# Start addresses of the moving operands relative to the weights in a two-layer decoder trunk

### What is the reference?

```python
def hybrid_layer(x, ...):
    h = rms_norm(x, g_mix_pre)
    proj = h @ w_in          # q/kv latents, rotary key, SWA q k v, SB q k v, 3 gates of 1024
    ...
    o_a = mla_branch(c_q, c_kv, k_rope, positions, g_q_lat, g_kv_lat, w_uq, w_ukv) @ w_o_mla
    o_b = swa_branch(q_swa, k_swa, v_swa, positions, swa_sinks) @ w_o_swa
    o_c = stick_breaking_branch(q_sb, k_sb, v_sb) @ w_o_sb
    ...
    mixed = gates[:, :, 0] * o_a + gates[:, :, 1] * o_b + gates[:, :, 2] * o_c
    x = x + rms_norm(mixed @ w_out, g_mix_post)
    h = rms_norm(x, g_mlp_pre)
    u = jnp.square(jax.nn.relu(h @ w_up))
    return x + rms_norm(u @ w_down, g_mlp_post)
```

### What was edited?

Only `place` offsets change; no instruction, size or order does. The weights (`w_hi`, `w_lo`, `cst`, and the side buffers `side_hi`, `side_lo`) stay at multiples of 512 bytes. Modulo 512 the moving operands now start at: `h_hi` 64, `h_lo` 128, `u_hi0` 32, `u_lo0` 256, `u_hi1` and `mix_hi` 352, `u_lo1` and `mix_lo` 128 (the region `r2` itself now starts at 256). `o_hi0`, `o_lo0` stay at 0. The small attention operands in `r2` and `r3` move with their regions, by 256 and by 128 modulo 512, and so does `x` (128), with `o_hi1` and `o_lo1` on it.

```diff
@@ -181,7 +181,10 @@
         trig = place("trig", [P, TRIG], F32)
         b_less = place("b_less", [P, DEPTH * KT], F32)
         at[0] += -at[0] % ROW
-        h_hi, h_lo = (place(n, [P, KT, SEQ], F32R) for n in ("h_hi", "h_lo"))
+        h = at[0]
+        h_hi = place("h_hi", [P, KT, SEQ], F32R, h + 64)
+        h_lo = place("h_lo", [P, KT, SEQ], F32R, h + 16384 + 128)
+        at[0] += 2 * 16384 + 512
         ring = at[0]
         raw = place("raw", [P, RING, CH], F32)
         w_lo = place("w_lo", [P, RING, CH], F32R, ring)
@@ -200,19 +203,19 @@
             return b_less[:, col:col + 1]
 
         r1 = at[0]
-        at[0] += 49152
+        at[0] += 49152 + 256
         o_hi = [place("o_hi0", [P, PAIRS, SEQ], F32R, r1)]
         o_lo = [place("o_lo0", [P, PAIRS, SEQ], F32R, r1 + 8192)]
         side_raw = place("side_raw", [P, 2, CH], F32, r1 + 8192)
         side_lo = place("side_lo", [P, 2, CH], F32R, r1 + 8192)
         side_hi = place("side_hi", [P, 2, CH], F32R, r1 + 24576)
         mix = place("mix", [P, KT, SEQ], F32, r1 + 32768)
-        u_hi = [place("u_hi0", [P, KT, SEQ], F32R, r1)]
-        u_lo = [place("u_lo0", [P, KT, SEQ], F32R, r1 + 16384)]
-        y = place("y", [P, KT, SEQ], F32, r1 + 32768)
+        u_hi = [place("u_hi0", [P, KT, SEQ], F32R, r1 + 32)]
+        u_lo = [place("u_lo0", [P, KT, SEQ], F32R, r1 + 16384 + 256)]
+        y = place("y", [P, KT, SEQ], F32, r1 + 32768 + 256)
 
         r2 = at[0]
-        at[0] += 36864
+        at[0] += 36864 + 384
         x_home = at[0]
         x = place("x", [P, KT, SEQ], F32)
         cqn_hi = place("cqn_hi", [P, 2, SEQ], F32R, r2)
@@ -240,14 +243,14 @@
         sb0_hi = place("sb0_hi", [P, 2, SEQ], F32R, r2 + 28672)
         sb0_lo = place("sb0_lo", [P, 2, SEQ], F32R, r2 + 28672 + 4096)
 
-        gate2 = place("gate2", [P, 4, SEQ], F32, r2)
+        gate2 = place("gate2", [P, 4, SEQ], F32, r2 + 96)
         vt = [place("vt0", [P, SEQ], F32, r2 + 16384), place("vt1", [P, SEQ], F32, r2 + 34816)]
         sp_hi = place("sp_hi", [P, CAUSAL_COLS], F32R, r2 + 24576)
         sp_lo = place("sp_lo", [P, CAUSAL_COLS], F32R, r2 + 24576 + 5120)
-        mix_hi = place("mix_hi", [P, KT, SEQ], F32R, r2)
-        mix_lo = place("mix_lo", [P, KT, SEQ], F32R, r2 + 16384)
-        u_hi.append(place("u_hi1", [P, KT, SEQ], F32R, r2))
-        u_lo.append(place("u_lo1", [P, KT, SEQ], F32R, r2 + 16384))
+        mix_hi = place("mix_hi", [P, KT, SEQ], F32R, r2 + 96)
+        mix_lo = place("mix_lo", [P, KT, SEQ], F32R, r2 + 16384 + 384)
+        u_hi.append(place("u_hi1", [P, KT, SEQ], F32R, r2 + 96))
+        u_lo.append(place("u_lo1", [P, KT, SEQ], F32R, r2 + 16384 + 384))
         xsq = place("xsq", [P, KT, SEQ], F32, r2)
         csq = place("csq", [P, 3, SEQ], F32, r2 + 16384)
         rs02, rst2, rstd2 = (place(n, [P, 2, SEQ], F32, r1 + 4096 * i)
@@ -278,7 +281,7 @@
         rsq = place("rsq", [P, SEQ], F32, r3 + 14336)
         hf = place("hf", [P, 3, SEQ], F32, r3 + 16384)
         gate = place("gate", [P, 2, SEQ], F32, r3 + 20480)
-        relu = place("relu", [P, 2, SEQ], F32, r2 + 32768)
+        relu = place("relu", [P, 2, SEQ], F32, r2 + 32768 + 384)
         usq = place("usq", [P, 2, SEQ], F32, r3 + 18432)
 
         cf = place("cf", [P, 3, SEQ], F32, r1 + 16384)
```

### What does the profiler show before the change?

How to read it: one execution, slowest core, us unless ns; L and a number is a source line. 1 busy time by engine, 2 the same in 40 slices (tenths; PEclk the granted TensorE clock), 3 DMA queues, 4 the chain that set the end, 5 groups by cost and what they waited for, 6 DMA issues and landing times.

```text
span 1749.6 us, 21889 instructions
## 1 busy us (share of the span) xinstructions
PE 1719.1 (98%) x8638; PEld 1448.8 (83%) x8638; DVE 1087.7 (62%) x1492; ACT 852.9 (49%) x1203; POOL 146.8 (8%) x140
## 2 busy tenths in 40 slices
PE   8999999999999999999999999999999999999997
PEld 6888878888898888888888888888888988888886
DVE  7887876675557534354587777866654665343545
ACT  7576666665445423221466755666544453232223
POOL 0111221111200000000001111211111000000000
PEclk9999999999999999999999999999999999999999
DMA  4221112222342222322321211122224222332222
GB/s 154 67 71 64 60 55 73 73 73 75 119 145 73 86 99 97 100 99 98 109 91 64 76 61 61 61 69 67 71 84 158 83 97 88 99 99 98 98 97 73
DMA packets 47638, 152.36 MB, mean 87 GB/s; under 512 B 5296, under 2 KB 9776, under 8 KB 47536
## 3 DMA queue, kind: packets, MB, share of 16 engines
q1 hardware_dynamic: 45520, 147.02, 25.4%
q10 hardware_dynamic: 2016, 3.94, 0.6%
HBM read 146.75 MB, written 4.19 MB: 86 GB/s over the span
## 4 chain that ended last, share of the span: by engine, by line
PE 83%; issue 6%; DVE 5%; ACT 3%; POOL 1%; DMA 1%; SPq 0%; ACTq 0%; DVEq 0%; POOLq 0%
PE bank L554 77%; PE bank L559 3%; PE bank L808 1%; PE bank L859 1%; DVE w_lo L1555 1%; POOL mix L2267 1%; DMA x<-in_x 1%; ACT w_hi L1011 1%; DVE hf L1602 0%; DVE x L1611 0%; ACT dn L1068 0%; DVE fb L1801 0%; ACT dn L1066 0%; PE bank L658 0%; DVE of L1674 0%
## 5 line engine op out<-in xcount | busy, mean ns | idle before, releaser
L554 PE MATMUL bank<-h_hi,w_hi 128*128 128x512 f32 (+1 forms) x1224 | 478.0, 391 | 6.7 <-DVE h_lo L1590 4.2
L554 PE MATMUL bank<-h_lo,w_hi 128*128 128x512 f32 (+1 forms) x1224 | 472.6, 386 | 0.0
L554 PE MATMUL bank<-h_hi,w_lo 128*128 128x512 f32 (+1 forms) x1224 | 472.3, 386 | 0.0
L1011 ACT ACTIVATE w_hi<-raw 128x1024 fp32r<-128x1024 f32 (+2 forms) x269 | 271.0, 1012 | 220.4 <-DMA raw<-in_w 219.9
L1555 DVE TENSOR_TENSOR w_lo<-raw,w_hi 128x1024 fp32r<-128x1024 f32 (+2 forms) x269 | 316.8, 1181 | 65.1 <-ACT w_hi L1011 58.4
L554 PEld LDWEIGHTS bank<-h_hi,w_hi 128*128 128x128 f32 x1224 | 230.8, 189 | 57.7 <-DVE h_lo L1590 6.7
L554 PEld LDWEIGHTS bank<-h_hi,w_lo 128*128 128x128 f32 x1224 | 230.5, 188 | 47.1
L554 PEld LDWEIGHTS bank<-h_lo,w_hi 128*128 128x128 f32 x1224 | 230.8, 189 | 44.8 <-issue 1.4
L554 PE MATMUL bank<-u_hi,w_hi 128*128 128x512 f32 (+1 forms) x560 | 208.0, 371 | 0.0
L554 PE MATMUL bank<-u_hi,w_lo 128*128 128x512 f32 (+1 forms) x560 | 207.7, 371 | 0.0
L554 PE MATMUL bank<-u_lo,w_hi 128*128 128x512 f32 (+1 forms) x560 | 207.7, 371 | 0.0
(11 more groups left out here) (259 smaller groups left out, 2755.5 us busy)
## 6 DMA issues: line engine op xcount, KB each, us to landing
raw<-in_w SPq DMA_DIRECT2D x251, 512.0 KB, 3.2
x<-in_x SPq DMA_DIRECT2D x16, 256.0 KB, 3.6
side_raw<-in_w SPq DMA_DIRECT2D x6, 512.0 KB, 4.9
x_spill<-x ACTq DMA_DIRECT2D x8, 256.0 KB, 2.2
x<-x_spill SPq DMA_DIRECT2D x8, 256.0 KB, 3.3
out_y<-x SPq DMA_DIRECT2D x8, 256.0 KB, 2.1
raw<-in_w SPq DMA_DIRECT2D x8, 192.0 KB, 2.4
raw<-in_w SPq DMA_DIRECT2D x8, 128.0 KB, 2.3
```

The source lines that it names most:

```text
L554: mm = pe.matmul(o, s, m, start=start and i == 0 and j == 0, stop=last and i == n - 1 and j == 2, skip_group_check=True)
L1011: act.activation(chunk_in(gc, w_hi, side_hi)[:, 0:w], chunk_in(gc, raw, side_raw)[:, 0:w], ACT.Copy)\
```

### How long did it take before?

| | |
|---|---|
| median time | 1749.42 us (1748.85 to 1749.99) |
| profiled execution: its own time / span in the trace | 1751.44 / 1749.6 us |
| PE (matmul) busy | 1719.1 us, 98% of the span, 8638 matmuls |
| PEld (weight load) busy | 1448.8 us, 83% |
| DVE / ACT / POOL busy | 62% / 49% / 8% |
| granted TensorE clock, mean | 0.996 of full speed |
| same, 1500 to 1550 us (down projections) | 1.00; PE 50.00 us busy of 50 |
| chain that ended last | PE 83%, of which line 554 (`three`) 77 points |
| DMA | 152.36 MB, mean 87 GB/s |

### What did the forecast say?

The prediction took TensorE to bound the kernel, busy for 98% of the span. It put the effect at about 0 for most matmuls, with a few us of gain at untested small distances: 1746 us, range 1715 to 1761 us.

### Faster or slower?

The edit cost 1.4% of the run time.

The changed kernel takes 1774.82 us (1773.88 to 1775.75) against 1749.42 us: ratio 1.0145, 95% interval 1.0102 to 1.0189, 25 us slower. That lies inside the 2% of "within 2%" and outside the forecast range of 1715 to 1761 us.

A forecast was written before the change was run, and what follows sets the result against it.

The forecast's parts named there:

- within 2%: Whole kernel: the forecast outcome that the time changes by no more than 2% either way, chance 0.82.
- TensorE bounds the kernel, and the change can act only through the step: TensorE is busy for 98% of the span; no instruction goes, so only the step between matmuls can change.
- A distance of 256 bytes wins nothing, so the whole effect is about 0: Value matmuls, odd head 1.92 us against even 1.90: no gain from 256 bytes, so about 0 for most of the sum.
- The slower side: Aligned streams are the good case; a distance costs 1.7 ns on each of 6170 matmuls: 10 us, 1760 us.
- The leftover of 13.4 ns: Down-tile steps of 226.7 ns exceed the 213.3 ns for 512 columns; the rest looks like a fixed weight-change cost.
- the 83 us: Upper limit of the gain if all leftover were an address clash: 6170 x 13.4 ns, giving 1667 us.
- About 1000 matmuls of 256 tokens: Passes moving h, u or mix, counted with about 5160 of 512 tokens in the 6170 that could gain or lose.
- natural trial: Odd heads' value weights, said to start 256 bytes further than even heads', taken as a test of distance: 1.92 against 1.90 us.

### Why was the prediction wrong?

**The cause of the 25 us.** Call the start of the moving operand minus that of the weights, modulo 512 bytes, their distance, and the average start-to-start step after the first ten or so matmuls of 512 tokens the settled step. At distance 0, as in the kernel before, the settled step is 226.7 ns; at the distances of the change it is 231 to 233 ns. Steps of h grew by 16.5 us in sum, of u by 7.6, of mix by 1.5 and of o by 0.8, out of 24.3 us between the first and the last matmul. It is the relation to the weights and not the place: with weights and activations all moved by the same 64 bytes the kernel took 1750.25 us, 0.9996 of before (0.9986 to 1.0006). Displacing h alone, by the change's 64 and 128 bytes, gave 1764.76 us, 1.0081 of before (1.0066 to 1.0096), and u stayed at 226.7 ns. And where only the low weights were moved by 128 bytes, between two otherwise equal kernels, the o matmuls, whose own operands had stayed, went from 226.7 to 231.1 ns. The settled steps of all runs:

| distance of high / low part from the weights, bytes | settled step, ns |
|---|---|
| 0 / 0 | 226.7 |
| 256 / 256 | 226.7 |
| 64 / 64 | 228.9 |
| 32 / 256 | 231.1 |
| 64 / 128 | 232.2, in some stretches 231.1 |
| 32 / 32, 128 / 128, 352 / 352, 448 / 448, 352 / 128 | 233.3 |
| 0 / 128 | 233.3, 231.1 or 228.9, by what ran before |
| 0 / 128, the low weights at 128 too | 231.1 |

**TensorE bounds the kernel, and the change can act only through the step: right.** All of the loss is in steps; no engine or queue took up any of it, and the idle time of PE ahead of the h matmuls stayed at 6.6 us against 6.7.

**A distance of 256 bytes wins nothing, so the whole effect is about 0: this step failed.** The prediction compared the twelve value matmuls of an odd head (1.92 us) with those of an even head (1.90 us), took the first for 256 bytes off and the second for 0, and carried the outcome over to the whole change. It failed twice. First, the two heads that it read have the same distance. A pair of heads takes 768 bytes of the value weights (and a block of four pairs 3072, six times 512), so head h starts at 256 x (h // 2 + h % 2) bytes, modulo 512; the rows are of heads 3 and 4, both at 0. Heads 1 and 2 are both at 256 and take the same two times, 1.92 and 1.90 us (PE timeline, kernel before):

```profile
81.39 0.40 PE L554 MATMUL bank<-p_hi,mv_hi 128*128 128x512 f32 x1
...
83.31 0.39 PE L554 MATMUL bank<-h_hi,w_hi 128*128 128x512 f32 x1
...
93.76 0.39 PE L554 MATMUL bank<-p_hi,mv_hi 128*128 128x512 f32 x1
...
95.66 0.39 PE L554 MATMUL bank<-h_hi,w_hi 128*128 128x512 f32 x1
```

The 0.02 us between odd and even come from the settling. In heads 1 to 4 six matmuls of 512 tokens run ahead of the values of an odd head and nine ahead of those of an even one. The first three steps of the values are 236, 228 and 233 ns in the odd head; in the even head much the same steps (235, 229, 232 ns) fall on the three extra matmuls ahead, and its values start with 231, 227 and 226 ns. Second, 256 was the only distance besides 0 that the kernel before has, and the change uses 32, 64, 128 and 352 (the 96 of the diff is added to a region that starts at 256). That 256 bytes win nothing turned out true, by luck as far as these rows go: with h at 256 and 256 bytes its tiles ran at 226.7 ns, as at 0. But it is the only other distance tried that is as cheap as 0; the others cost 2.2 to 6.7 ns a matmul, and nothing had measured them.

**The slower side: right in direction, its size off by about three.** The prediction named aligned streams as the good case and priced a distance at 1.7 ns a matmul, from the same 20 ns over twelve value matmuls: 10 us, 1760 us. The settled steps of the changed kernel are 5.6 ns (h), 4.4 ns (`u0`) and 6.7 ns (`u1`, mix) longer. The 1.7 ns were no price of a distance at all, as the equal distances of heads 3 and 4 show. Nor could those twelve matmuls have shown one: they are of four widths, and the stream needs up to ten matmuls of 512 tokens to settle (six steps of 230, 230, 236, 229, 232, 231 ns at the start of a tile that follows them, before 226.7).

**The leftover of 13.4 ns is a fixed cost of changing weights: half right.** No placement tried has a settled average below 226.7 ns, so none of the 83 us that the prediction put as the most to be won was there for these distances. But the leftover is not fixed: it is 13.3 ns over 512 columns at 2.4 GHz (213.3 ns) at best, and 20 ns at the dear distances. This case's matmuls, each with new weights, took 226.7 ns at a granted clock of 1.00. The Trainium skill, "TensorE: Matmul & The Clock Gate", section "Wait — 56ns, not 53.3ns?", gives 215.7 ns from start to start for 512 columns once warm. It does not say whether the weights change from one matmul to the next; for matmuls that do change them the trace does not agree, and the measurement decides.

**About 1000 matmuls of 256 tokens counted like the others: they did not pay.** Together the 256-token matmuls of h, u and mix took 123.9 us, 1.3 us less than before; the median step of h in them fell from 120 to 118 ns. The cost is one of the 512-token stream, not one per change of weights.

**What remains open.** Two simple rules fell. That a matmul pays for its own distance: with only the low parts at 128 bytes the matmuls of the high parts, at 0, took 236 and 230 ns, and one and the same stretch of mix tiles went from 228.9 to 233.3 ns after a single longer step. That only a change of distance costs: 32, 128, 352 and 448 bytes, the same for both parts, are at 233.3 ns. Nor is it enough that the moving operand has distance 0 to the weights that load beside it: with the low weights moved along with the low parts the step was 231.1 ns and the kernel 1.0108 of before (1.0092 to 1.0124). What the two streams share, and how long it remembers, was not isolated.

### What carries over to other kernels?

Keep the moving operand and the stationary operand of fp32r matmuls at the same place modulo 512 bytes, high and low parts alike; plain alignment of all buffers to 512 bytes does it, and here it was worth 1.4% (a common distance of 256 bytes was tried in one run, for h, and was as good). A spacer put between buffers for another reason can cost this silently, since no wait shows it: compare the start-to-start steps of a long tile, after its first ten matmuls. Before a difference inside a trace is taken for a natural trial, work out from the program that the two sides differ in the quantity in question, and look at what ran ahead of each; even then it speaks only for the value that it has.

### What did the runs show of the hardware that was not expected?

- The settled averages take few values: 226.7 and 233.3 ns, 6.7 ns apart, and between them 228.9, 231.1 and 232.2, which are the values of mixtures of the two (two to one, one to two, one to five). The single steps are not of two kinds, though: they lie between 224 and 241 ns.
- The stream has a memory. With all distances 0 a disturbance dies out within ten matmuls. With the low parts at 128 bytes several patterns persist at the same addresses: 236, 234, 230 ns, or 227, 234, 226 ns, and in some h tiles a longer one of 231.1 ns on average; a single step of 233 ns stood between the cheap pattern and the dear one, which then lasted to the end of the stretch.
- The pace is set by the places of weights and moving operand together: 0.9996 of before with everything moved by 64 bytes, against 1.0081 with h moved alone. The Trainium skill, "TensorE: Matmul & The Clock Gate", section "Step-by-step: what each phase is for", gives TensorE two independent read ports, one for each. The ports may be separate, but these two ratios show that the relative place of what they read still matters.
- Single steps of 224 ns occur, below the settled 226.7 (in the kernel with low parts and low weights at 128 bytes: 224, 232, 226, 236, 235, 234), but only in patterns whose average is higher, or while the stream settles.
